# Turns of the recurrence's operands and roots: plain matmul with the identity in place of the matmul engine's transpose form

**Profiler page.** The page is one execution under the profiler, slowest core; times in us unless marked ns, Lnnn a source line. Parts: engine busy times, 40 slices in busy tenths (PEclk is TensorE's granted clock), DMA queues, the critical chain, the costliest instruction groups (busy, mean ns, idle before and its releaser), DMA issues.

```text
span 3593.4 us, 75635 instructions
## 1 busy us (share of the span) xinstructions
PE 3366.4 (94%) x32810; PEld 2517.2 (70%) x32810; DVE 1629.7 (45%) x2736; ACT 1029.4 (29%) x1689; POOL 1100.8 (31%) x720
## 2 busy tenths in 40 slices
PE   8987899879979999989999989999999999989998
PEld 3435678633337766778888875558888888868886
DVE  3246742321127877544334361125666666633333
ACT  3033232211124245341111131243333333242221
POOL 0052142123322100143223220025555555334441
PEclk9998899889989999999999999999999999989999
DMA  4311054259962300121111114430000000012221
GB/s 159 129 47 77 24 200 176 83 203 380 360 263 88 131 13 2 71 94 59 70 49 71 71 48 175 150 140 11 15 15 15 15 15 11 3 71 94 106 101 52
DMA packets 63384, 346.39 MB, mean 96 GB/s; under 512 B 17323, under 2 KB 17339, under 8 KB 26321
## 3 DMA queue, kind: packets, MB, share of 16 engines
q1 hardware_dynamic: 40608, 293.62, 21.1%
q0 software_dynamic: 18736, 36.94, 3.0%
q10 hardware_dynamic: 3712, 11.01, 0.8%
HBM read 379.77 MB, written 28.84 MB: 114 GB/s over the span
## 4 chain that ended last, share of the span: by engine, by line
PE 81%; DVE 7%; ACT 4%; DMA 3%; issue 3%; POOL 1%; ACTq 0%; DVEq 0%; POOLq 0%
PE psum L469 24%; PE psum L481 11%; PE psum L482 11%; PE psum L483 11%; PE psum L2370 4%; PE psum L3321 3%; ACT arena L885 2%; PE psum L2397 2%; PE psum L3304 1%; PE psum L499 1%; PE psum L3608 1%; DMA ring<-in_wall,arena 1%; DVE stat L942 1%; PE psum L495 1%; PE psum L2703 1%
## 5 line engine op out<-in xcount | busy, mean ns | idle before, releaser
L469 PE MATMUL psum<-arena 64*64 64x64 f32 (+5 forms) x13464 | 642.5, 237 | 53.5 <-issue 14.4
L469 PEld LDWEIGHTS psum<-arena 64*64 64x64 f32 (+2 forms) x13464 | 532.4, 141 | 123.1 <-issue 88.7
L529 POOL TENSOR_TENSOR ring_low<-ring,slab_high 128x2048 fp32r<-128x2048 f32 x66 | 303.9, 4619 | 599.4 <-ACT slab_high L522 599.4
L481 PE MATMUL psum<-h_high,slab_high 128*128 128x512 f32 (+1 forms) x1008 | 357.4, 355 | 2.6 <-POOL ring_low L529 2.6
L482 PE MATMUL psum<-h_low,slab_high 128*128 128x512 f32 (+1 forms) x1008 | 357.2, 354 | 0.0
L483 PE MATMUL psum<-h_high,ring_low 128*128 128x512 f32 (+1 forms) x1008 | 357.0, 354 | 0.0
L469 PE MATMUL psum<-arena,ring 128*128 128x512 f32 (+3 forms) x880 | 335.6, 541 | 1.8 <-DVEq L1431 1.0
L469 PEld LDWEIGHTS psum<-arena,ring 128*128 128x128 f32 (+2 forms) x880 | 163.2, 187 | 170.6 <-issue 161.6
L1092 DVE TENSOR_TENSOR arena<-arena,psum 128x512 f32<-128x512 f32 x66 | 39.5, 598 | 470.3 <-PE psum L483 466.1
L481 PEld LDWEIGHTS psum<-h_high,slab_high 128*128 128x128 f32 x1008 | 191.0, 190 | 29.5 <-POOL ring_low L529 2.8
L482 PEld LDWEIGHTS psum<-h_low,slab_high 128*128 128x128 f32 x1008 | 191.1, 190 | 26.2
(11 more groups left out here) (519 smaller groups left out, 6263.7 us busy)
## 6 DMA issues: line engine op xcount, KB each, us to landing
ring<-in_wall SPq DMA_DIRECT2D x181, 1024.0 KB, 5.7
arena<-in_wall SPq DMA_DIRECT2D x96, 1024.0 KB
spill<-arena ACTq DMA_DIRECT2D x8, 768.0 KB, 11.2
arena<-spill POOLq DMA_DIRECT2D x16, 384.0 KB, 3.5
filters<-arena POOLq DMA_DIRECT2D x2, 2048.0 KB, 6.7
arena<-filters POOLq DMA_DIRECT2D x2, 2048.0 KB, 14.5
arena<-moe_out POOLq DMA_DIRECT2D x8, 512.0 KB, 7.0
arena<-in_tabs POOLq DMA_DIRECT2D x2, 1536.0 KB, 11.5
```

What stands on the lines that cost most here:

```text
L469: last = L.eng.matmul(out, a, b, start=(i == 0), stop=(i == len(pairs) - 1))
L481: L.eng.matmul(out, a_hi, b_hi, start=(i == 0), stop=False)
L529: L.eng.tensor_tensor(m.low[:, n % SLOTS, :], m.ring[:, n % SLOTS, :], m.high_of(n).bitcast(F32), ALU.subtract).then_inc(m.sem("slab_split ...
```

**Starting point.**

| | before |
|---|---|
| median of 3 runs | 3595.08 us (3594.24 to 3597.67) |
| span of the profiled execution | 3593.4 us |
| TensorE matmul, busy | 3366.4 us, 94%, 32810 records |
| TensorE weight load, busy | 2517.2 us, 70%, 32810 records |
| VectorE, busy | 1629.7 us, 45% |
| GpSimd, busy | 1100.8 us, 31% |
| ScalarE, busy | 1029.4 us, 29% |
| chain that ended last | TensorE 81%, VectorE 7%, ScalarE 4% |

**Computes.**

```python
def step(S, inp):
    w_t, k_t, v_t, kk_t, a_t = inp[:5]
    sa = jnp.einsum('bhvk,bhk->bhv', S, -kk_t)
    S = (S * w_t[:, :, None, :] + sa[..., None] * (kk_t * a_t)[:, :, None, :]
         + v_t[..., None] * k_t[:, :, None, :])
    y = jnp.einsum('bhvk,bhk->bhv', S, inp[5]) if len(inp) == 6 else None
    return S, y
...
kk = kk * lax.rsqrt(jnp.maximum(jnp.sum(kk * kk, axis=-1, keepdims=True), 1e-24))
...
mu = jnp.mean(wkv, axis=-1, keepdims=True)
var = jnp.mean(jnp.square(wkv - mu), axis=-1, keepdims=True)
gn = ((wkv - mu) * lax.rsqrt(var + GN_EPS)).reshape(B, T, H * N) * ln_g + ln_b
```

**Patch.** Both helpers that turn a 128x128 float32 tile call `matmul` with the identity as the moving operand, where they called `transpose` with the same two operands. The source tile is the stationary operand in either form. The turns in other stages of the program are left as they were.

```diff
@@ def turn_pair_tensor(L, m, src, tiles):
     for t in range(lo, hi):
-        last = L.eng.transpose(ps[:, (t - lo) * P:(t - lo + 1) * P], src[:, t * P:(t + 1) * P], m.tab("ident"))
+        last = L.eng.matmul(ps[:, (t - lo) * P:(t - lo + 1) * P], src[:, t * P:(t + 1) * P], m.tab("ident"), start=True, stop=True)
     last.then_inc(L.bank_full, 1)
@@ def token_turns_tensor(L, m, ps, src, n):
     for t in range(n):
-        last = L.eng.transpose(ps[:, t * P:(t + 1) * P], src[:, t * P:(t + 1) * P], m.tab("ident"))
+        last = L.eng.matmul(ps[:, t * P:(t + 1) * P], src[:, t * P:(t + 1) * P], m.tab("ident"), start=True, stop=True)
     return last
```

**Predicted.** The prediction took TensorE to bound the recurrence: about 390 of 416 turns on the path, at 0.12 us more each, add 47 us, for 3643 us, with a range of 3622 to 3666 us.

**After the run.** Slower: a run takes 1.3% more time than it did.

| | before | after |
|---|---|---|
| median | 3596.38 us (4 runs, 3594.24 to 3599.79) | 3640.38 us (4 runs, 3638.62 to 3645.08) |
| span of the profiled execution | 3593.4 us | 3643.1 us |
| TensorE matmul records | 32810 | 33226 |

The kernel is slower by 44.0 us: the ratio is 1.0133, with a 95% interval of 1.0117 to 1.0148, which is 42 to 53 us. It has 416 more matmul records (33226 - 32810), one for each of the 416 turns (a turn is the transposition of one 128x128 tile on TensorE).

The account below looks back on a forecast made before the run.

Parts of the forecast that it names:

- A turn goes from one record to two: Operand and root turns on TensorE: each of 416 turns gains one matmul record and a weight load.
- Another record costs about 0.12 us, set by the load: Turns in TensorE's chain: price between 0.11 and 0.122 us more a turn, set by the weight load.
- Nearly all of it lies on the path, except the first unit: Recurrence: about 390 of 416 turns lie on the path; the first unit's 24 hide behind GpSimd and VectorE.
- The sum: Whole recurrence: 390 turns on the path at 0.12 us each cost 47 us.
- the clock: Turns in low-clock stretches: some 10 us more, unless those stretches keep their length in time.
- The way to the other side: Recurrence: plain records hold 2.4 GHz and mostly fill slack before state updates, near 3590 us; little weight, 3% for faster.
- The dear end: Turns on TensorE: the second record's own load of about 0.19 us is not overlapped, giving 3680 us.

**Why the prediction was right, and where it was off.**

**The outcome and its cause.** Forecast were 3643 us; measured are 3640.4 us, 44.0 us over the kernel before. The main cause is one more matmul record, with its load of 128x128 float32 weights, for each of 416 turns, 392 of which lie on the chain, on the engine that bounds the recurrence. The number that shows it: with every turn done twice in the old transpose form, and no plain matmul at all, the kernel took 3643.3 us, ratio 1.0130, as against 1.0133 for the change. With plain matmuls of one record each (bfloat16 upper halves) it took 3585.3 us, ratio 0.9973. So the number of records costs, and the form as such doesn't.

**"A turn goes from one record to two."** Right. The records of the 336 operand turns went from 336 to 672, those of the 80 root turns from 80 to 160. It could be read from the profile before: a plain float32 matmul with the same weight shape had two records each, at 80 calls and 160 records. The Trainium skill, "FP8 and Floating Point Precision", section "TensorE Precision Notes", states that true float32 takes four passes through the array. The trace fits that as two records of two passes: in the kernel before, 64 records of 512 columns took 27.48 us of the chain, 0.429 us each, which is 2 cycles a column at 2.4 GHz.

```profile
2392.17 27.48 PE psum L469 x64
```

**"Another record costs about 0.12 us, set by the load."** Right. Six turns grew from 0.81 to 1.53 us and twelve from 1.46 to 2.88 us, or 0.12 us more a turn, at 2.4 GHz. With each turn cut into four records of 64 columns, a record still took 0.118 us at 2.4 GHz, so the load of 128x128 float32 weights sets it and not the columns.

**"Nearly all of it lies on the path, except the first unit."** Right. In the chain that ended last, 386 of the 416 turns lie within the recurrence and six just ahead of it. Its operand turns grew by 34.4 us and its root turns by 9.2 us. With the 80 root turns put back into the transpose form the kernel took 3629.5 us, 10.9 us less than the change. The 24 turns of the first unit cost nothing, since GpSimd's start of the inverse ended later there (at 2442.7 us) than the turns, by less than 1 us.

**The sum, 47 us against 44 us.** The price of the turns was about right, and that the sum came within 3 us is partly luck, since two terms that it lacked nearly cancel. The first is the clock, which the forecast had only with the other sign, as some 10 us more for turns at 1.2 GHz. The stretches at 1.2 GHz shrank from 61.2 to 37.4 us in sum, an estimated 12 us of TensorE's work at full clock. That shows in the chain twice. The turns grew by 43.6 us and not by 47 us: before, 118 of them ran wholly or mostly at 1.2 GHz, after, 46. And the small products, which the change doesn't touch, fell by 6.4 us. With 1.4 us more in all else, the recurrence grew by 38.5 us. The second term is the other 5.5 us of the difference between the medians, which lie outside the recurrence; 0.7 us of them are the six root turns ahead of it, and the rest isn't explained. It doesn't come with the second record: with bfloat16 turns of one record each the kernel was 9.4 us faster and its recurrence 14 us shorter, which leaves the same 5 us. These remainders set medians beside one profiled execution each, and in those the point where the recurrence begins moved by up to 10 us between kernels (2431.0 to 2440.9 us) whose programs are nearly the same up to there.

**The way to the other side: plain records keep the clock up and fill slack.** It was given little weight, rightly. The clock did stay up longer, but not by the plain form: turns done twice in the transpose form shrank the slow stretches nearly as much (from 61.2 to 40.8 us), and plain bfloat16 turns of one record each didn't shrink them (64.6 us). Twice the records of 128 float32 columns shrank them, in either form; four records of 64 columns a turn made them much longer. What came back is an estimated 12 us, about a quarter of the price. Nor was there slack: no wait stands in front of the state's products that follow the turns.

**The dear end, 3680 us, if the second load isn't overlapped.** It didn't come. The load's record reads 192 ns, but 24 records follow each other at 0.120 us. The length of a load's record isn't its price.

**What to carry to other kernels.**

Count records before calls: a float32 matmul is two on TensorE's queue, each with its weight load, and the transpose form of the same operands is one, so with 128x128 weights and 128 moving columns the plain form cost about twice as much (2.88 us for 1.46 us, twelve turns). Read the price from the distance of such records in the chain of waits, in a place with the same weight shape, and not from their length. Work added to the engine on the path came through nearly in full, but work taken from it only until the next engine is level: with bfloat16 turns, 44 us less of turns in the chain made the recurrence only 14 us shorter.

**What the runs showed of the hardware that was not expected.**

Records of 64 columns behind full weight loads didn't bring TensorE's clock up, though the engine never rested. With each float32 turn cut into four such records, the granted clock over 17 us (86 matmul records, nearly all of them turns; matmuls busy 17.00 us, loads 16.29 us) was 0.50, that is 1.2 GHz. It had fallen after products of the state with waits of VectorE between them and 12 records of two columns, and it was back at 2.4 GHz only behind 56 products of 64x64. With two records of 128 columns a turn in the same place it rose to 2.4 GHz before the turns were over. In the first kernel the recurrence lost 99 us to the clock, in the second 27.5 us. Whether columns, data or something else in these records decides isn't separated.

The clock rose behind records of the transpose form as it did behind plain ones: with each turn done twice in the transpose form the granted clock went from 0.50 to 0.73 to 1.00 in three windows of 2 us within the turns. The Trainium skill, "TensorE: Matmul & The Clock Gate", section "Part 4: PE-mode transpose", says that the full clock doesn't engage for the transpose form. For float32 this trace differs, and the measurement decides.
